# Four narrow feed-forward products interleaved with the next pair's wide ones, and the first norm's stages put in another order

## The diff under test

The four 128-column products of tile 0 are no longer a pass of their own. `feed_forward_beside` takes one item of the second pair (gate, then up), and for each of its two products and each of the eight chunks issues the three 512-column matmuls of that product and then the three 128-column matmuls of a held one; banks for the second pair come from other rings, and the held item is marked used at the end of its function. In the first norm each engine's order is another: VectorE runs a tile's squares and inverse and then the gain of the tile two before, ScalarE's high parts trail by two, and the three item splits come after all four tiles. The three small loads have a semaphore each, the tables are loaded first, and the transposes wait for the tables alone.

```diff
--- before.py
+++ after.py
@@ -475,7 +475,7 @@
             def turn_norm(norm, tile, ring="all"):
                 s = norm.buffer(tile)
                 pe.wait_ge(*at("normed", norm.tag, tile))
-                pe.wait_ge(*at("small_in"))
+                pe.wait_ge(*at("tables_in"))
                 for half in range(norm.width // 512):
                     bank = claim(ring, ("turned", norm.tag, tile, half), ("gained", norm.tag, tile, half))
                     for c in range(4):
@@ -554,10 +554,8 @@
 
 
 
-            for step in turns(4, TILES, 1):
-                for k, tile in step:
-                    if k == 2:
-                        turn_norm(mix_norm, tile)
+            for tile in range(TILES):
+                turn_norm(mix_norm, tile)
             ready = mix_norm.done(TILES - 1)
             feature_major("q", xt, ready, 8)
 
@@ -930,25 +928,38 @@
 
             ff_held, ff_banks = [], []
 
-            def feed_forward_first(last):
-                columns_ = slice(0, P) if last else slice(P, SEQ)
-                if not last:
-                    ff_held.extend(take() for _ in range(2))
-                    for kind in ("silu", "up"):
-                        for c in range(2):
-                            ff_banks.append(claim("attn", (kind + "_product", 0, c), (kind, 0, c)))
-                pe.wait_ge(*at(*ff_norm.done(BACKWARD[-1 if last else -2])))
-                for m, bank in enumerate(ff_banks):
-                    n, w = ff_held[m // 2]
-                    wait_item(n)
-                    e = m % 2
+            def first_products(m, k, columns_, tiles):
+                w, e = ff_held[m // 2][1], m % 2
+                return mm3(ff_banks[m][:, columns_], [h[:, k * 256 + e * P:k * 256 + (e + 1) * P] for h in w],
+                           [h[:, k, tiles, :] for h in xt], k == 0, k == CHUNKS - 1)
+
+            def feed_forward_first():
+                for kind in ("silu", "up"):
+                    ff_held.append(take())
+                    for c in range(2):
+                        ff_banks.append(claim("attn", (kind + "_product", 0, c), (kind, 0, c)))
+                pe.wait_ge(*at(*ff_norm.done(BACKWARD[-2])))
+                for m in range(len(ff_banks)):
+                    wait_item(ff_held[m // 2][0])
                     for k in range(CHUNKS):
-                        done = mm3(bank[:, columns_], [h[:, k * 256 + e * P:k * 256 + (e + 1) * P] for h in w],
-                                   [h[:, k, 0:1, :] if last else h[:, k, 1:TILES, :] for h in xt], k == 0, k == CHUNKS - 1)
-                    if last:
-                        done.then_inc(*up("banks_filled", ("silu", "up")[m // 2] + "_product", 0, e))
-                        if e == 1:
-                            mark("banks_filled", "item_used", n)
+                        first_products(m, k, slice(P, SEQ), slice(1, TILES))
+
+
+            def feed_forward_beside(kind, i):
+                n, w = take()
+                wait_item(n)
+                pe.wait_ge(*at(*ff_norm.done(BACKWARD[-1])))
+                for e in range(2):
+                    c = 2 * 1 + e
+                    bank = claim(("fill", "attn")[i], (kind + "_product", 0, c), (kind, 0, c))
+                    for k in range(CHUNKS):
+                        done = mm3(bank, [h[:, k * 256 + e * P:k * 256 + (e + 1) * P] for h in w],
+                                   [h[:, k] for h in xt], k == 0, k == CHUNKS - 1)
+                        late = first_products(2 * i + e, k, slice(0, P), slice(0, 1))
+                    done.then_inc(*up("banks_filled", kind + "_product", 0, c))
+                    late.then_inc(*up("banks_filled", ("silu", "up")[i] + "_product", 0, e))
+                mark("banks_filled", "item_used", ff_held[i][0])
+                mark("banks_filled", "item_used", n)
 
             for s in range(STEPS2):
                 if s < len(units2):
@@ -974,15 +985,16 @@
                     if s == TURNED[r] and r == TILES - 1:
                         turn_norm(attn_norm, tile, "attn")
                     if s == HALVED[-2] and r == TILES - 1:
-                        feed_forward_first(False)
+                        feed_forward_first()
 
 
 
             mark("banks_filled", "ff_normed")
             for part, chunks in enumerate(FF_PARTS):
                 if part == 0:
-                    feed_forward_first(True)
-                for pair in range(0 if part else 1, chunks // 2):
+                    for i, kind in enumerate(("silu", "up")):
+                        feed_forward_beside(kind, i)
+                for pair in range(0 if part else 2, chunks // 2):
                     for kind in ("silu", "up"):
                         n, w = take()
                         wait_item(n)
@@ -1056,21 +1068,19 @@
 
 
 
-            A.dma_start(columns[:, :], t["columns"]).then_inc(*up("small_in", by=16))
-            A.dma_start(tables[:, :], t["tables"]).then_inc(*up("small_in", by=16))
+            A.dma_start(tables[:, :], t["tables"]).then_inc(*up("tables_in", "tables_in", by=16))
+            A.dma_start(columns[:, :], t["columns"]).then_inc(*up("columns_in", "columns_in", by=16))
             A.dma_start(v_sink_rows[:, :], t["rows"][0:1, 0:144].to_broadcast([P, 144])).then_inc(
-                *up("small_in", "small_in", by=16))
-
-            for step, now_ in enumerate(turns(4, TILES, 1)):
-                for k, tile in now_:
-                    if k == 1:
-                        norm_scale(mix_norm, tile)
-                    if k == 3:
-                        norm_high(mix_norm, tile)
-                if step == 4:
-                    split_next()
-            split_next()
-            split_next()
+                *up("sinks_in", "sinks_in", by=16))
+
+            for tile in range(TILES):
+                norm_scale(mix_norm, tile)
+                if tile >= 2:
+                    norm_high(mix_norm, tile - 2)
+            norm_high(mix_norm, TILES - 2)
+            norm_high(mix_norm, TILES - 1)
+            for _ in range(LEAD):
+                split_next()
 
             for c in range(CHUNKS):
                 if c % 2 == 1:
@@ -1597,20 +1607,17 @@
 
 
 
-            for step, now_ in enumerate(turns(4, TILES, 1)):
-                for k, tile in now_:
-                    if k == 0:
-                        norm_square(mix_norm, tile)
-                    if k == 1:
-                        norm_inverse(mix_norm, tile)
-                    if k == 2:
-                        dve.wait_ge(*at("small_in"))
-                        norm_gain(mix_norm, tile)
-                if step == 4:
-                    split_next()
-            split_next()
-            split_next()
-            dve.wait_ge(*at("small_in"))
+            for tile in range(TILES):
+                norm_square(mix_norm, tile)
+                norm_inverse(mix_norm, tile)
+                if tile >= 2:
+                    dve.wait_ge(*at("columns_in"))
+                    norm_gain(mix_norm, tile - 2)
+            norm_gain(mix_norm, TILES - 2)
+            norm_gain(mix_norm, TILES - 1)
+            for _ in range(LEAD):
+                split_next()
+            dve.wait_ge(*at("sinks_in"))
             V.tensor_scalar(neg_sinks[:, :], sink_row, -1.0, None, ALU.mult).then_inc(*up("neg_sinks", "neg_sinks"))
 
             for _ in range(4):
@@ -2250,14 +2257,10 @@
                     G.tensor_tensor(xt_low[where], xt_gained[where], xt_high[where].bitcast(F32), ALU.subtract).then_inc(
                         *up("xt_low", "xt_low", norm.tag, tile, half))
 
-            for step, now_ in enumerate(turns(4, TILES, 1)):
-                for k, tile in now_:
-                    if k == 3:
-                        norm_low(mix_norm, tile)
-                if step == 4:
-                    split_next()
-            split_next()
-            split_next()
+            for tile in range(TILES):
+                norm_low(mix_norm, tile)
+            for _ in range(LEAD):
+                split_next()
```

## The computation

```python
def rmsnorm(x, g):
    xf = x.astype(jnp.float32)
    y = xf * lax.rsqrt(jnp.mean(xf * xf, axis=-1, keepdims=True) + EPS)
    return (y * g.astype(jnp.float32)).astype(x.dtype)

def first_block(x, ln_mix_g, w_in, b_in, ...):
    ...
        xn = rmsnorm(h, ln_mix_g[l])
        z = xn @ w_in[l] + b_in[l]
...
def second_block(x, positions, pre_mix_norm, w_in, ...):
    ...
        x = x + rms_norm(y, post_mix_norm[l])
        h = rms_norm(x, pre_ffn_norm[l])
        f = (jax.nn.silu(h @ w_gate[l]) * (h @ w_up[l])) @ w_down[l]
        x = x + rms_norm(f, post_ffn_norm[l])
    return x
```

## Where the time went without the edit

| what | value |
|---|---|
| device time, median of 3 (lowest to highest) | 2377.45 us (2376.05 to 2378.98) |
| device time of the profiled execution | 2378.36 us |
| its span in the profile | 2376.6 us |
| TensorE busy | 2241.9 us, 94% of the span |
| VectorE, ScalarE, GpSimd busy | 1521.7, 978.7, 603.7 us |
| mean granted TensorE clock | 0.973 |
| share of the chain that ended last | PE 66%, DVE 20%, ACT 7%, DMA 4%, issue 2% |
| load of `tables` (300 KB), start to landing | issued at 1.25 us, 6.0 us |
| load of `v_sink_rows` (72 KB), start to landing | issued at 1.73 us, 8.6 us |

### One profiled run, no edit

The page is one execution under the profiler, slowest core; times in us unless marked ns, Lnnn a source line. Parts: engine busy times, 40 slices in busy tenths (PEclk is TensorE's granted clock), DMA queues, the critical chain, the costliest instruction groups (busy, mean ns, idle before and its releaser), DMA issues.

```text
span 2376.6 us, 27493 instructions
## 1 busy us (share of the span) xinstructions
PE 2241.9 (94%) x11105; PEld 1930.9 (81%) x11105; DVE 1521.7 (64%) x2411; ACT 978.7 (41%) x1418; POOL 603.7 (25%) x337
## 2 busy tenths in 40 slices
PE   6999999999899999999999999999989887999998
PEld 4756887889899989988888988888768666888887
DVE  3475334799998888846766767878855564332333
ACT  3453333333248988933233332333342533222322
POOL 1000002335463454424433434434120101000000
PEclk9999999999899999999999999999989997899999
DMA  4101333226357999987888888999522102323222
GB/s 147 55 18 58 107 106 107 98 74 199 129 167 257 353 345 345 348 320 296 303 302 307 323 319 306 376 350 358 207 87 89 45 1 80 106 89 105 90 99 79
DMA packets 127551, 448.65 MB, mean 189 GB/s; under 512 B 9408, under 2 KB 58688, under 8 KB 98752
## 3 DMA queue, kind: packets, MB, share of 16 engines
q1 hardware_dynamic: 31536, 225.46, 26.7%
q0 software_dynamic: 36864, 134.23, 15.5%
q10 hardware_dynamic: 59024, 87.20, 10.3%
HBM read 403.86 MB, written 42.99 MB: 188 GB/s over the span
## 4 chain that ended last, share of the span: by engine, by line
PE 66%; DVE 20%; ACT 7%; DMA 4%; issue 2%; POOL 0%; ACTq 0%; POOLq 0%; DVEq 0%
PE bank L463 21%; PE bank L464 20%; PE bank L465 20%; ACT hot_w L1263 2%; DVE low L1531 2%; ACT staged L1278 2%; ACT high L1024 2%; DVE hot L1910 1%; DMA row_normed<-in_u_experts,row_i 1%; PE bank L615 1%; DVE top_i L1773 1%; DVE key_score L1775 1%; DVE top_i L1779 1%; DVE same L1874 1%; DVE top_v L1777 1%
## 5 line engine op out<-in xcount | busy, mean ns | idle before, releaser
L1531 DVE TENSOR_TENSOR low<-raw,high 128x2048 fp32r<-128x2048 f32 x183 | 419.4, 2297 | 490.0 <-ACT high L1024 488.4
L463 PE MATMUL bank<-xt_high,high 128*128 128x384 f32 (+2 forms) x1768 | 651.5, 368 | 23.5 <-POOL xt_low L2250 13.9
L464 PE MATMUL bank<-xt_low,high 128*128 128x384 f32 (+2 forms) x1768 | 637.3, 360 | 0.0
L465 PE MATMUL bank<-xt_high,low 128*128 128x384 f32 (+2 forms) x1768 | 637.1, 360 | 0.0
L1024 ACT ACTIVATE high<-raw 128x2048 fp32r<-128x2048 f32 x211 | 402.7, 1912 | 281.6 <-DMA raw<-in_v_experts 125.8
L463 PEld LDWEIGHTS bank<-xt_high,high 128*128 128x128 f32 x1768 | 341.3, 193 | 63.7 <-issue 27.9
L465 PEld LDWEIGHTS bank<-xt_high,low 128*128 128x128 f32 x1768 | 340.8, 193 | 27.3
L464 PEld LDWEIGHTS bank<-xt_low,high 128*128 128x128 f32 x1768 | 341.7, 193 | 25.6 <-issue 0.2
L463 PE MATMUL bank<-high,weight_high 128*128 128x512 f32 x768 | 298.8, 389 | 1.6 <-DVE weight_low L1951 1.6
L465 PE MATMUL bank<-high,weight_low 128*128 128x512 f32 x768 | 299.0, 389 | 0.0
L464 PE MATMUL bank<-low,weight_high 128*128 128x512 f32 x768 | 298.9, 389 | 0.0
(11 more groups left out here) (262 smaller groups left out, 3182.3 us busy)
## 6 DMA issues: line engine op xcount, KB each, us to landing
raw<-in_weights SPq DMA_DIRECT2D x83, 1024.0 KB, 4.8
raw<-in_u_tiles SPq DMA_DIRECT2D x64, 1024.0 KB, 7.5
raw<-in_v_experts SPq DMA_DIRECT2D x64, 1024.0 KB, 7.4
expert_gates<-staged ACTq DMA_DIRECT2D x12, 2048.0 KB, 11.3
gate_in<-expert_gates ACTq DMA_DIRECT2D x32, 768.0 KB, 11.7
spilled_hidden<-hidden ACTq DMA_DIRECT2D x20, 768.0 KB, 8.0
hidden<-spilled_hidden ACTq DMA_DIRECT2D x20, 768.0 KB, 9.0
resid<-in_x SPq DMA_DIRECT2D x4, 512.0 KB, 6.8
```

What stands on the lines that cost most here:

```text
L463: T.matmul(o, l[0], r[0], start=first, stop=False)
L464: T.matmul(o, l[0], r[1], start=False, stop=False)
L465: return T.matmul(o, l[1], r[0], start=False, stop=last)
L1531: V.tensor_tensor(low_items[n % RING][:, :], raw_items[n % RING][:, :], high_items[n % RING][:, :].bitcast(F32), ALU.subtract).then_inc(*u ...
```

## On the chip

Change in run time: -0.46%.

| | before | after |
|---|---|---|
| device time, median (runs) | 2377.68 us (8) | 2366.62 us (8) |
| lowest to highest | 2373.81 to 2378.98 us | 2361.99 to 2372.49 us |
| profiled execution, device time and span | 2378.36, 2376.6 us | 2368.85, 2367.1 us |
| TensorE busy | 2241.9 us | 2236.0 us |

The ratio is 0.9954, 95% interval 0.9941 to 0.9968: 11.1 us off the medians and 9.5 us off the spans of the two profiled executions. The traces place those 9.5 us in two stretches.

A forecast was written before the change was run, and what follows sets the result against it. Only TensorE or its wait was taken to set the pace at both edited places; 7.0 us from the first norm plus 7.3 us from the feed-forward gave 14.3 us off 2377.45, so 2363.2 us, range 2358 to 2370.

The forecast's parts named there:

- The clock: Feed-forward: beside wide matmuls the clock rises within about 4 us, so 96 narrow ones cost 10.2 us, half of 20.5.
- The size of the feed-forward's gain: Feed-forward, narrow pass and second pair: 43.4 us before becomes 36.1 us, a gain of 7.3 us.
- The new wait for the second pair's first item: Feed-forward start: TensorE needs that item at once; its low part ends at 2011.5 us, not 2009.4, costing 2.1 us.
- Two terms: Feed-forward: 2 us lost until the clock rises, and full-clock matmuls of 10.2 us narrow plus 21.8 us wide.
- The step that failed: First norm: GpSimd's four tiles, 2.5 us each, end near 24 to 25 us instead of 31.45, removing 7 us.
- The forecast that the later loads of items would still come in time: Feed-forward's later items: freed later, but by the split times still come 2 us ahead of need.
- The earlier start: First norm: TensorE is busy nearly without a gap behind it, so the 7 us shift reaches the end.
- The forecast rival: Feed-forward: mixed stream stays at half clock, 66.2 us in place of 43.4, time 2393 us; slower by over 0.2% 0.04.

## Looking back

### Why the prediction was right in direction and high in size

The main cause of the measured gain of 11.1 us (9.5 us between the two traces) is twofold: 96 narrow matmuls of the feed-forward run at full TensorE clock instead of half, worth 5.4 us after a new wait of 2.1 us, and TensorE's first product starts earlier, worth 4.0 us. Each part alone gave about what it gives in the whole: the ratio to the kernel before was 0.9977 with only the feed-forward's narrow and wide products interleaved and the first norm as it was, 0.9981 with only the first norm and its loads changed, and the product of the two, 0.9958, lies beside the 0.9954 of both together. The forecast was 14.3 us and 2363.2 us; the measured 2366.6 us lies in its range of 2358 to 2370. Both stretches gave less than forecast, 4.0 us for 7.0 and 5.4 for 7.3. The 1.6 us between the 11.1 and the 9.5 lie in no stretch of the two traces and are within the spread of the runs, whose interval covers gains of 7.6 to 14.0 us; so that the measured median came as near to 2363.2 us may in part be luck. With the 9.5 us of the traces alone the time would be about 2368 us, still in the range.

**The clock: right, and shown.** The prediction said that 96 narrow matmuls (128 columns) cost 20.5 us because they ran at half clock, and would cost half of that beside wide ones (512 columns), once these had brought the clock up. They did. Order is enough for it: with the same 96 put back into one uninterrupted pass, but behind 48 wide matmuls, the pass took 10.7 us at granted clock 1.00. So what the change brings is order, not mixing. Before, the stream that began after the idle stretch was the narrow one, and it did not bring the clock from 1.2 to 2.4 GHz in 20.5 us; it rose 2.2 us into the wide ones. Wherever wide ones came first, or were mixed in, it rose 3.0 to 6.1 us after the start. The Trainium skill, "TensorE: Matmul & The Clock Gate", section "What's actually happening", says that "the default state is throttled, and activity releases the throttle"; by that rule the trace agrees for wide and mixed streams, while the 96 narrow ones, for which the profile shows TensorE busy throughout, did not release it in 20.5 us; there the measurement decides.

**The size of the feed-forward's gain: 7.3 us forecast, 5.4 measured.** The new wait for the second pair's first item was 2.1 us, as forecast. Two terms were too small. The half clock lasted 6.0 us, not 4, and cost 2.9 us, not 2. And the 192 matmuls at full clock take 32.9 us, not 32.0: a chunk of three wide and three narrow ones takes 1.03 us, where 3 x 0.2275 + 3 x 0.107 is 1.00. So from the norm's release to the third pair it is 2.1 + 2.9 + 32.9 = 37.9 us, against the forecast 36.1 and the 43.4 of before.

**The step that failed: "GpSimd's four tiles, 2.5 us each and bound one behind the other, should end near 24 to 25 us".** This is the path of the first norm, where GpSimd makes the low parts that TensorE's first product waits for, two per tile. The new order takes away the gaps in which GpSimd waited for the next tile (its eight low parts now follow each other from 12.8 us on), but it also brings VectorE's item splits to the same time as GpSimd's last low parts. Both are subtractions that read two operands from SBUF, and they slow each other: a low part of 1.27 us takes 3.3 us, a split of 2.29 us takes up to 3.36. The forecast put nothing down for this. The last low part ended at 27.3 us, and 7.0 us of gain became 4.0. The changed kernel's splits (durations ns: shortest, median, longest):

```profile
L1541 DVE TENSOR_TENSOR low<-raw,high x3: 2754/3346/3357, 20.1 to 26.1; 128x2048 fp32r<-128x2048 f32 x3
```

This was shown by holding the splits back until GpSimd was done: the eight low parts then took 10.37 us in place of 14.47, and TensorE started at 25.45 us, 1.9 us earlier than with the first norm changed and the splits not held. The trace of before had the sign of it, four low parts in a row that took 6.53 us, where tiles of two low parts elsewhere took 2.49 us each, 5.0 us for four: the first of them took 2.85 us beside a split. Before, a tile of two low parts, and the summary of the line:

```profile
18.98 2.49 POOL L2250 TENSOR_TENSOR xt_low<-xt_gained,xt_high 128x512 fp32r<-128x512 f32 x2 [1.51 <-ACT xt_high L1054]
...
L2250 POOL TENSOR_TENSOR xt_low<-xt_gained,xt_high x8: 1258/1267/2850, 15.0 to 30.1; 128x512 fp32r<-128x512 f32 x8
```

The Trainium skill, "SBUF — State Buffer", section "SBUF: two separate sides", names the port pair that VectorE and GpSimd share an exclusive lock, taken also by a VectorE operation with two SBUF inputs against a GpSimd one that reads SBUF. The trace agrees: beside VectorE's gains, which read one operand from PSUM, the low parts kept their 1.27 us.

**Nothing given back.** The forecast that the later loads of items would still come in time held: after its start at 2007.5 us TensorE waits for no item, and the remaining 323.8 us of the span, from 2043.3 us on, are as long as before. The earlier start also reached the end as forecast: with the first norm alone changed, the stretch from the feed-forward's norm to the end stayed at 369.6 us. The forecast rival, that the mixed stream would not lift the clock and the time would be 2393 us, did not happen in either trace that has the mixed stream.

What stays open: why the half clock at the feed-forward's start lasted 6.0 and 6.1 us in the two traces of the interleaved form and 3.0 and 3.3 us in the two that begin with 24 or more wide matmuls. Four traces do not tell the mix from where the start happens to fall. Not told apart is what the first norm's new order and the tables' own semaphore gave: with both, the transposes began at 8.21 us instead of 10.46, and the last tile was scaled 7.2 us earlier. Also not tried is the whole change with VectorE's splits held back and the narrow products in blocks; with the first norm alone changed, the held splits brought TensorE's start 1.9 us forward, and with the feed-forward alone changed, issuing each product's 24 wide matmuls and then 24 narrow ones ended 1.5 us sooner than three and three in turn.

### What to carry to other kernels

Where TensorE has stood idle, let wide matmuls go first and keep the narrow ones for when the clock is up: the same 96 narrow matmuls took 20.5 us at the head of the stretch and 10.7 us behind 48 wide ones. When a reordering packs engines closer, ask which instructions now meet: a VectorE and a GpSimd operation that both read two SBUF operands should not run side by side on the path that sets the pace, and one wait on the engine that is early can be worth more than its earlier start (here VectorE waited 5.65 us, and TensorE started 1.9 us sooner). Before adding a gain from durations, look in the old trace for the same instruction with two durations, as the low part here had 1.27 and 2.85 us before anything was changed.

### What the runs showed of the hardware that was not expected

- A narrow stream of 96 matmuls of 128 columns, each with its own weight load, stayed at the clock it found: 20.5 us at granted clock 0.50 (0.213 us each) where it began after an idle stretch, 10.7 us at 1.00 (0.111 us each) where it came behind wide ones.
- A low part of 128x512 on GpSimd took 1.27 us alone and beside VectorE's PSUM reads (1.67 us the first one of the new order, which runs beside VectorE's squares of a tile), and 3.3 us beside VectorE's 128x2048 splits; the splits in turn took up to 3.36 us instead of 2.29.
- The same untouched code took between 1972.7 and 1979.7 us in seven executions, so a single pair of spans would have given 1.6 us for the feed-forward part alone, where the stretch that it changes gave 5.4.
